# One order of attention steps for another on TensorE, ScalarE and VectorE, in a two-layer hybrid encoder

## The chip, the core and the metric

The kernel runs on one core of a Trainium2 chip. The metric is the device time of one execution in microseconds, the median of the runs shown. A core has engines with instruction queues of their own: TensorE (PE in the profile, its weight loads PEld), VectorE (DVE), ScalarE (ACT), GpSimd (POOL) and SyncE (SP, which only issues DMAs here). Each engine executes its queue strictly in order, and the engines wait for one another on semaphores. An instruction that waits holds up everything behind it on its engine.

## The reference, cut to what matters

Two layers act on 1024 prompt tokens and on 8 sample requests of 16 tokens each, so on 9 tiles of 128 tokens (8 of the prompt, 1 of the samples). A layer modulates and normalises its input, applies one input projection (1024 to 2752 columns), runs three head groups (a gated convolution, latent attention, local attention with sinks), and closes with one output projection (1024 to 1024) and a gated residual. The change is about the latent attention, which is this in the reference:

```
s = (einsum('bqhd,bkhd->bhqk', q_nope, k_nope) + einsum('bqhd,bkd->bhqk', q_rope, k_rope)) * MLA_SCALE
s = where(mask, s, NEG)
p = softmax(s, axis=-1)
o = einsum('bhqk,bkhd->bqhd', p, v)
out_mla = o * silu(m_g)
```

The mask is causal by chunks of 64 for the prompt. The sample requests attend to 512 cached positions and to their own 16 tokens.

## The kernel before, in words

Everything is written by hand for each engine (functions under `@block.tensor`, `@block.scalar`, `@block.vector`, `@block.sync`). A layer runs in three parts: the chunks of the input projection (L949, each a sum of three products of high and low parts of the operands), then the attention stage that this document is about, then the output projection (L949 again). The local attention and the convolution run inside the chunks.

The attention stage handles groups in the order prompt tile 2, 0, 1, 3, samples 0, prompt 4, samples 1, prompt 5, samples 2, prompt 6, samples 3, prompt 7 (`ORDER`). A prompt group has four jobs (one a head, numbered through: 36 jobs in all) and one unit for every key tile that it sees (44 units). Four sample pairs are groups of one job and two units. The steps are these, by their letters in the order strings:

- r `rope` and l `latent` on TensorE (q_rope L1295, q_latent L1307) make the rotary and the latent queries, six and twelve times. ScalarE turns the halves of each rope result (four copies, L1616), VectorE combines them (three instructions, L2083). Latent results are copied out of PSUM by ScalarE (even numbers, L1740) or VectorE (odd numbers, L2086). Eight steps of this kind share four PSUM banks, bank after bank (`RING`).
- k, q, z split keys and queries into high and low parts on ScalarE and VectorE, for prompt tiles from 3 on.
- s `scores` on TensorE (L1343, L1356, L1366), x `maxima` on VectorE (L2282), e `exp` on ScalarE (L1749), n `norm` on VectorE (reciprocal L2296 and scaling L2085).
- t `turn` transposes the probabilities of one unit on TensorE (L1390, L1387), c `copy` brings them to SBUF, alternately by ScalarE (L1838) and VectorE (L2086), w `weigh` multiplies them with the values (L1403, L1407, L1410).
- o `out` (ScalarE, L1759, L1765) copies a finished group, for samples by way of d `drain` (ScalarE, L1775) and a `back` (TensorE, L1416); u `up` projects it on TensorE (L1429), and VectorE gates it.
- m `mod` and its `modT` (f) are rows of the modulation that the gate and the next layer need (TensorE L940 and L1462, VectorE copies between). There are twelve in the first layer and four in the last. Their weights come by DMA into two slots, and a slot is loaded again when its row has been multiplied.
- v `weights` and h `half` on ScalarE and VectorE prepare the output projection: v splits the first output weights (L1611), h the mixed activations (L1818, L1977). b `samples` and g `fill` are small preparations for the sample groups on VectorE.

Three strings fix in which order each of the three engines issues these steps, the same for both layers. `steps` turns a string into a list, and each next letter of a kind takes the next number of its kind, so the numbers of one kind never change places:

```
done = [(LETTERS[c], todo[LETTERS[c]].pop(0)) for c in order]
```

The waits belong to the steps, and go with them wherever they stand. Those that the text needs:

```
if m == 0:                                                   # q_latent, L1301
    pe.wait_ge(mq_l.sem, mq_l.at(lane.layer, 2))
pe.wait_ge(expd.sem, expd.at(lane.layer, BANKS_FREE[j] + 1)) # scores: its bank is read
pe.wait_ge(pt_c[COPIER[n]].sem, pt_c[COPIER[n]].at(lane.layer, COPIES[n]))   # weigh: turned and copied
act.wait_ge(w_in[s].sem, w_in[s].at(lane.layer, count))      # weights (split_w): DMA landed
act.wait_ge(pv.sem, pv.at(lane.layer, g["units"][-1] + 1))   # drain
pe.wait_ge(own_out.sem, own_out.at(lane.layer, i + 1))       # back: after drain
```

`mq_l` tells that VectorE has written the low part of the combined query weights (`mq_lo`, L2220), which it does right before the attention stage, after ScalarE's high part (`mq_hi`, L1729). A `turn` waits that the copy two units earlier is done and, at the first unit of a group, that the group's last `norm` is done. A first `weigh` of a group waits for the `out` of the group before it. SyncE's order of loads is worked out from the places of `mod` and of the samples' last `weigh` in TensorE's order.

Of the kernel before, what the change touches and what calls it, by code (L numbers as in the profile page):

```python
# [172 lines left out]
for _j in range(NJOBS):  # L173
# [12 lines left out]
               m="mod", f="modT", k="keys", q="query", z="stack", b="samples", v="weights", h="half",  # L186
               g="fill", a="back", d="drain")
TENSOR_ORDER = (
    "rrrrlllllllslsrsrslslslslsssstmtwftwsssmtwfssmtwftuwsmtwftwtwssmtwstuwstwfsstwtuaswtwmtwfstwmtwfssmtwstuwsatwftwstws"
    "twstwmtwstwtuwfsasmtwtwstwtwtwtwftwtwmtwtuatwwftwmtwtuwtwftwuw")  # L190
SCALAR_ORDER = (
    "rrrlrlklleqerzreelkeelqeeceeceeoeeqcoeecozcezeeceoqeecdzoececeoqezceedoceceecoceedoececechcocdocvvccho")
VECTOR_ORDER = (
    "rrlrrllkxlnxqnxrxrxxnlxnlxxkxnmcnfnnxxnnnnmcxfxbmxfgnxnunncmqcxfqxnxmcnxungnxcfnxqxncunxmcnfxmgcnfxqnmxxcunnxfcnxgnc"
    "xnxcmxcunnfxxmncnxcncfhcmcufcvmvcufcuh")

def steps(order, latents, copies):
# [2344 lines left out]
```

## Time and profile before

| what | us |
|---|---|
| median of 3 runs | 1180.49 (1180.04 to 1180.88) |
| the profiled execution's own time | 1182.32 |
| its span, first to last instruction | 1179.2 |
| attention stage of layer 0 in the trace, first rope matmul to first output product | 341.2 to 504.4 |
| attention stage of layer 1 | 909.6 to 1061.3 |

The profile describes one execution. Its span lies 3.1 us inside that execution's own time, and that time is 1.8 us above the median of the unprofiled runs. Matmuls overlap, so their listed durations are modelled and run past the start of the next one; what a step takes of TensorE is best read from start to start.

### The profile page before, as it was taken

How to read it: one execution, taken by the hardware profiler on the slowest of the kernel's cores; microseconds unless marked ns; L12 is line 12 of the kernel's file. 1: busy time of each engine (PE TensorE's matmuls, PEld its weight loads, DVE VectorE, ACT ScalarE, POOL GpSimd, SP SyncE). 2: the span in 40 equal slices, each digit the busy share in tenths (PEclk: the TensorE clock that was granted, in tenths of full speed). 3: DMA queues.
4: the chain of work that ended last, by engine and by line, in shares of the span. 5: the costliest groups of instructions: out<-in, count | busy, mean ns of one | idle time of the engine just before them, and what ended most of it. 6: DMA issues, size and time to landing. Idle time of an engine off the chain costs nothing.

```text
span 1179.2 us, 17991 instructions
## 1 busy us (share of the span) xinstructions
PE 1147.8 (97%) x7220; PEld 1027.3 (87%) x7220; DVE 620.3 (53%) x1064; ACT 465.7 (39%) x843; POOL 60.8 (5%) x46
## 2 busy tenths in 40 slices
PE   5999999999999999999999999999999999999996
PEld 5799999999996666699999999999999766769996
DVE  4842323336368876662385233333554888666135
ACT  4832323222266553441265223422224755454122
POOL 1000001000000000002120000100000000000211
PEclk8999999999999999999999999999999999999998
DMA  9621211111224442383131211111202361106003
GB/s 344 246 76 36 65 42 52 37 36 32 66 85 161 144 145 89 98 310 116 42 112 37 76 36 36 53 37 40 64 14 94 114 199 46 45 31 238 1 28 134
DMA packets 68796, 107.70 MB, mean 91 GB/s; under 512 B 3952, under 2 KB 59376, under 8 KB 66416
## 3 DMA queue, kind: packets, MB, share of 16 engines
q1 hardware_dynamic: 68720, 106.67, 26.9%
q8 instruction: 50, 0.82, 0.3%
q14 instruction: 26, 0.21, 0.1%
HBM read 93.91 MB, written 11.70 MB: 90 GB/s over the span
## 4 chain that ended last, share of the span: by engine, by line
PE 89%; DVE 7%; ACT 3%; DMA 1%; issue 1%; POOL 0%; POOLq 0%; SPq 0%; DVEq 0%; ACTq 0%
PE psum L949 57%; PE psum L1356 6%; PE psum L1410 5%; PE psum L1390 3%; PE psum L940 1%; DVE h_lo L1977 1%; ACT rot L1616 1%; PE psum L1429 1%; PE psum L1344 1%; DVE w_lo L2083 1%; PE psum L1307 1%; PE psum L1343 1%; PE psum L1192 1%; PE psum L1366 1%; PE psum L1371 1%; PE psum L1226 1%
## 5 line engine op out<-in xcount | busy, mean ns | idle before, releaser
L949 PE MATMUL psum<-h_hi,w_hi 128*128 128x384 f32 x1392 | 472.4, 339 | 3.4 <-DVE x L2084 1.7
L949 PE MATMUL psum<-h_lo,w_hi 128*128 128x384 f32 x1392 | 465.3, 334 | 0.0
L949 PE MATMUL psum<-h_hi,w_lo 128*128 128x384 f32 x1392 | 465.3, 334 | 0.0
L949 PEld LDWEIGHTS psum<-h_hi,w_hi 128*128 128x128 f32 x1392 | 261.3, 188 | 9.6 <-issue 7.2
L949 PEld LDWEIGHTS psum<-h_hi,w_lo 128*128 128x128 f32 x1392 | 261.5, 188 | 0.5 <-issue 0.5
L949 PEld LDWEIGHTS psum<-h_lo,w_hi 128*128 128x128 f32 x1392 | 261.3, 188 | 0.0
L2083 DVE TENSOR_TENSOR w_lo<-raw,w_hi 128x1024 fp32r<-128x1024 f32 x61 | 77.3, 1268 | 185.9 <-ACT w_hi L1611 185.3
L1611 ACT ACTIVATE w_hi<-raw 128x1024 fp32r<-128x1024 f32 (+1 forms) x62 | 65.3, 1054 | 227.9 <-PE psum L949 144.2
L1410 PE MATMUL psum<-pT,ckv 128*128 128x512 f32 x144 | 74.0, 599 | 0.8 <-ACT oL_s L1765 0.8
L1676 ACT ACTIVATE probs_p<-psum,nmax 128x128 f32<-128x128 f32 (+1 forms) x72 | 25.2, 362 | 117.8 <-DVE esink L2083 117.8
L783 POOL TENSOR_TENSOR sq_a<-sq_a,sq_a 128x768 f32<-128x768 f32 x12 | 22.1, 1841 | 724.8 <-ACT sq_a L1514 724.8
L2084 DVE SCALAR_TENSOR_TENSOR x<-psum,mod,x 128x768 f32<-128x768 f32 (+1 forms) x32 | 24.0, 751 | 66.2 <-PE psum L949 65.4
L2282 DVE TENSOR_REDUCE smax<-psum 128x1 f32<-128x640 f32 (+7 forms) x72 | 55.1, 765 | 2.5
L1749 ACT ACTIVATE probs_lo<-psum,nmax,q_scale 128x384 f32<-128x384 f32 (+7 forms) x52 | 41.3, 795 | 36.1 <-DVE nmax L2085 18.1
L1616 ACT ACTIVATE rot<-psum 32x384 f32<-32x384 f32 (+1 forms) x72 | 50.3, 698 | 3.3 <-PE psum L1295 1.0
L1514 ACT ACTIVATE sq_a<-x 128x768 f32<-128x768 f32 x16 | 13.5, 846 | 87.1 <-DVE x L2084 87.1
L2084 DVE SCALAR_TENSOR_TENSOR mix<-psum,mix 64x256 f32<-64x256 f32 (+1 forms) x54 | 27.6, 512 | 35.0 <-PE psum L1192 21.1
L1838 ACT ACTIVATE pT<-psum 128x512 f32<-128x512 f32 (+1 forms) x44 | 25.0, 568 | 51.1 <-issue 28.2
L1390 PEld LDWEIGHTS psum<-ident,probs_lo 128*128 128x128 f32 x216 | 26.1, 144 | 18.5 <-issue 17.8
L1390 PE MATMUL psum<-ident,probs_lo 128*128 128x128 f32 x216 | 36.8, 279 | 0.0
L2086 DVE COPY pT<-psum 128x512 f32<-128x512 f32 (+1 forms) x44 | 28.8, 656 | 11.8 <-PE psum L1390 9.9
L1356 PE MATMUL psum<-ckv_hi,qa_hi 128*128 128x512 f32 (+1 forms) x72 | 33.4, 464 | 0.1
(255 smaller groups left out, 1463.5 us busy)
## 6 DMA issues: line engine op xcount, KB each, us to landing
raw<-in_w_in SPq DMA_DIRECT2D x18, 1024.0 KB, 5.4
raw<-in_w_mod SPq DMA_DIRECT2D x15, 1024.0 KB, 5.1
first_mod<-in_w_mod_first SPq DMA_DIRECT2D x8, 1024.0 KB, 14.9
raw<-in_w_out SPq DMA_DIRECT2D x10, 768.0 KB, 5.8
tab<-in_c_rope SPq DMA_DIRECT2D x6, 1152.0 KB, 5.0
x<-in_xT SPq DMA_DIRECT2D x3, 1536.0 KB, 9.8
x<-in_xT SPq DMA_DIRECT2D x2, 2304.0 KB, 11.7
x<-x_scratch SPq DMA_DIRECT2D x2, 2304.0 KB, 10.5
```

Source lines behind the costliest of these rows:

```text
L949: mm = pe.matmul(psum[:, bank, 0:BLK], w_[:, k, :], h[:, k, blk(n)], start=(k == 0 and i == 0), stop=(k == KD - 1 and i == 2))
L1356: mm = pe.matmul(to, q, k[:, a:b], start=(n == 0), stop=(n == 4))
L1390: mm = pe.transpose(out[:, tile(h)], probs(g["jobs"][h])[:, tile(i)], ident[:])
L1410: mm = pe.matmul(psum[:, 6, :], ckv[:, g["keys"][i], :], pT[:, n % 3, :], start=(i == 0), stop=last_one)
L1611: lane.link(act.activation(view(w_hi[w_slot(c)]), src, ACT.Copy), hi_w)
L1616: ins = act.activation(pick(rot[a:a + 32, :]), src[b:b + 32], ACT.Copy)
L1676: act.activation(probs_p[t % 2][:, h, 0:w], local_s[:, h // 2, P * (h % 2):P * (h % 2) + w], ACT.Exp, bias=nmax[:, s, h:h + 1], scale=SWA_ ...
L1749: lane.link(act.activation(as_scores(j, p_view(j)), s_view(j), ACT.Exp, bias=nmax[:, s, 0:1], scale=scale, accum_out=psum_p[:, s, 0:1]), expd)
L2083: tt = lambda *a, sig=None: lane.link(dve.tensor_tensor(*a), sig)
L2084: stt = lambda *a, sig=None: lane.link(dve.scalar_tensor_tensor(*a), sig)
L2086: cp = lambda *a, sig=None: lane.link(dve.tensor_copy(*a), sig)
L2282: lane.link(dve.tensor_reduce(smax[:, s, 0:1], s_view(j), AX.XY if even_banks(j) else AX.X, ALU.max))
```

## The change

The three strings are replaced. Every letter occurs as often as before, so the same 178 steps on TensorE, 102 on ScalarE and 154 on VectorE are issued, each with its operations, buffers and waits; only their order within each engine differs. The places that the text speaks of:

- TensorE begins with rope 0, latent 0, rope 1, rope 2, four latents, rope 3 (before: four ropes, then seven latents). Scores 0 to 3 then come in a row, after eight latents and five ropes.
- Turns and weighs come in pairs more often (`ttww`), and a weigh stands further behind its turn.
- VectorE takes maxima 8 to 11 later among the norms; `half` 0 moves to near its end.
- ScalarE's first `weights` step, which stood after `drain` 3, `out` 10 and the copy of unit 38, now stands before these three, right after the copy of unit 36.
- SyncE's order of loads, worked out from the new places, is the same list as before in both layers.

```diff
--- before.py
+++ after.py
@@ -186,14 +186,13 @@
                m="mod", f="modT", k="keys", q="query", z="stack", b="samples", v="weights", h="half",
                g="fill", a="back", d="drain")
 TENSOR_ORDER = (
-    "rrrrlllllllslsrsrslslslslsssstmtwftwsssmtwfssmtwftuwsmtwftwtwssmtwstuwstwfsstwtuaswtwmtwfstwmtwfssmtwstuwsatwftwstws"
-    "twstwmtwstwtuwfsasmtwtwstwtwtwtwftwtwmtwtuatwwftwmtwtuwtwftwuw")
+    "rlrrllllrlllrssssrllssllssmstsftstswmstswwfssmttfwsusmwstwfttswmttwuswtfwswuswtsatsttwwmstwtsftmwsfwmtstwwtusastfwwt"
+    "twwwsmtstwusttfwwstaswtwwtmwtfwmtwtwtuwttwtfatmtwwwtutwwftwwuw")
 SCALAR_ORDER = (
-    "rrrlrlklleqerzreelkeelqeeceeceeoeeqcoeecozcezeeceoqeecdzoececeoqezceedoceceecoceedoececechcocdocvvccho")
+    "rrlrlkrlrelqerezeellkeeecceqeeeeoeeoezceeqcocecezeoeqedcozceeqeceoceedcoeczceeceoedocecechoccvdcocvcho")
 VECTOR_ORDER = (
-    "rrlrrllkxlnxqnxrxrxxnlxnlxxkxnmcnfnnxxnnnnmcxfxbmxfgnxnunncmqcxfqxnxmcnxungnxcfnxqxncunxmcnfxmgcnfxqnmxxcunnxfcnxgnc"
-    "xnxcmxcunnfxxmncnxcncfhcmcufcvmvcufcuh")
-
+    "rrlrllrklxxrqxxrnxllnnxnxxmnnxkncfnxnxxmnxnxnfbcmxfgxqxunnxnncmqcxfnxmncgnuxcfnxnuxqxcxcmnnngxncfmxqnfcxmxcuxfnnxcgm"
+    "cxnxnuncxnfncxxncmnfcmncucfvmccuvcfhuh")
```

## Rows read from the trace of the kernel before

**Rows 1.** The page, its first part: busy time, share of the span, instructions of each engine

```profile
PE 1147.8 (97%) x7220; PEld 1027.3 (87%) x7220; DVE 620.3 (53%) x1064; ACT 465.7 (39%) x843; POOL 60.8 (5%) x46
```

**Rows 2.** Busy time of the engines by stretch, in the attention stages; columns in the first line

```profile
core 0: us, PE busy (x) PEld busy (x) DVE busy (x) ACT busy (x) POOL busy (x), PEclk, DMA share, GB/s
...
425.00:450.00 25.00, 24.81 (x178) 17.09 (x171) 16.91 (x40) 11.88 (x24) 0.00 (x0) 1.00 0.54 180
450.00:475.00 25.00, 24.64 (x161) 16.78 (x160) 14.65 (x33) 9.21 (x18) 0.00 (x0) 1.00 0.14 44
475.00:504.00 29.00, 28.51 (x183) 18.79 (x182) 17.22 (x28) 13.40 (x20) 0.00 (x0) 1.00 0.41 128
341.20:504.40 163.20, 161.24 (x1019) 111.41 (x1018) 121.86 (x284) 87.31 (x176) 0.00 (x0) 1.00 0.40 129
...
909.60:1061.30 151.70, 149.36 (x859) 104.73 (x858) 117.04 (x268) 87.36 (x176) 0.00 (x0) 1.00 0.26 85
...
993.00:1018.00 25.00, 24.81 (x144) 18.35 (x143) 16.97 (x40) 13.00 (x27) 0.00 (x0) 1.00 0.16 53
...
1043.00:1061.00 18.00, 16.85 (x101) 11.18 (x100) 9.79 (x12) 9.16 (x13) 0.00 (x0) 1.00 0.14 43
```

**Rows 3.** Timeline of TensorE, start of layer 0's attention: start, us, engine, line, what [idle before]

```profile
341.17 0.42 PE L1295 MATMUL psum<-cq_hi,w_uqr_hi 128*128 128x384 f32 x1
...
345.42 0.33 PE L1307 MATMUL psum<-cq_hi,mq_hi 128*128 128x384 f32 x1
...
353.95 0.88 PE L1343 MATMUL psum<-ckvT,qa 128*128 128x384 f32 x2 [0.69 <-DVE qa L2086]
```

**Rows 4.** Timeline of VectorE and ScalarE in the same stretch

```profile
342.37 1.42 DVE L2083 TENSOR_TENSOR mq_lo<-psum,mq_hi 128x512 fp32r<-128x512 f32 x2
...
346.99 0.56 DVE L2083 TENSOR_TENSOR qr<-psum,tab 128x384 f32<-128x384 f32 x1
...
354.44 1.36 DVE L2083 TENSOR_TENSOR kr_lo<-krT,kr_hi 128x1152 fp32r<-128x1152 f32 x1
...
342.63 6.16 ACT L1616 ACTIVATE rot<-psum 32x384 f32<-32x384 f32 x12 [0.52 <-PE psum L1295]
```

**Rows 5.** VectorE to the end of its `samples` step: the stretch's busy time, the last instructions

```profile
355.80:390.06 34.26, 34.26 (x188) 22.64 (x188) 29.24 (x91) 21.83 (x52) 0.00 (x0) 1.00 0.51 170
...
389.44 0.62 DVE L2086 COPY qas<-qa 128x256 f32<-128x256 f32 x2
```

**Rows 6.** Timeline of TensorE: the turn that follows scores 19 in layer 0

```profile
408.78 0.27 PE L1387 MATMUL psum<-ident,probs_s 128*128 128x128 f32 x1
```

**Rows 7.** Timeline of TensorE: transposes, weighs and scores of layer 0 and layer 1

```profile
446.01 0.38 PE L1390 MATMUL psum<-ident,probs_hi 128*128 128x128 f32 x2
446.59 1.12 PE L1410 MATMUL psum<-pT,ckv 128*128 128x512 f32 x2 [0.19 <-ACT oL_s L1765]
...
973.50 0.38 PE L1390 MATMUL psum<-ident,probs_hi 128*128 128x128 f32 x2
973.72 1.02 PE L1410 MATMUL psum<-pT,ckv 128*128 128x512 f32 x2
974.82 0.41 PE L1356 MATMUL psum<-ckv_hi,qa_hi 128*128 128x320 f32 x1
...
1047.45 1.09 PE L1407 MATMUL psum<-ckv_c,pT 128*64 128x128 f32 x16 [0.66 <-DVE pT L2086]
```

**Rows 8.** Timelines of TensorE and ScalarE: the turn right behind `mod` 10, `weights` 0 and 1

```profile
487.96 0.44 PE L1390 MATMUL psum<-ident,probs_lo 128*128 128x128 f32 x2
...
494.33 2.15 ACT L1611 ACTIVATE w_hi<-raw 128x1024 fp32r<-128x1024 f32 x2 [1.90 <-DMA raw<-in_w_out]
```

**Rows 9.** TensorE's longest wait, and granted clock (PEclk) in stretches near the kernel's start

```profile
PE psum L887 <- ACT sq L1497: 10.6, 1, 10.6
...
20.00:27.00 7.00, 7.00 (x49) 5.33 (x53) 6.00 (x5) 0.84 (x2) 2.30 (x1) 0.52 1.05 392
...
34.00:60.00 26.00, 24.34 (x197) 20.13 (x190) 23.24 (x34) 22.27 (x33) 0.00 (x0) 1.00 0.55 205
```

## The prediction

> **What bounds the kernel now.** I read the page first: TensorE is busy for 97% of the span, VectorE for 53% [rows 1]. So only what TensorE waits for can be won, and since every step stays, nothing is won outside the two attention stages. The busy times by stretch come next. In layer 0's stage TensorE is busy for 161.24 of 163.20 us, in layer 1's for 149.36 of 151.70 [rows 2]. The idle parts, 1.96 and 2.34 us, are what the view shows of the prize. The timeline shows that it is more: a weigh that waited for `out` begins 0.58 us after the last transpose before it, one that didn't wait 0.21 later [rows 7]. So 0.37 us was lost and 0.19 is shown, because a matmul's modelled end runs on into the wait. I count late starts at twice the idle shown, some 8 us in both stages, and no order can win more.
>
> The last thing to see is VectorE. From 355.80 (the end of the first key split [rows 4]) to 390.06 (the end of `samples`) it is busy for 29.24 of 34.26 us with some hundred instructions, so that little but the short gaps between them is left, while TensorE has no idle time at all [rows 5]. In that stretch the two engines are bound together. Later VectorE has room (16.91 of 25.00 us, and less [rows 2]).
>
> **The change, part by part.** No instruction is added or removed, and SyncE's list of loads stays as it is. So all is in the waits. I walked the new lists by hand through this stage, with each step's length as the timeline has it from start to start, and 0.1 to 0.3 us from one engine's end to the other's start.
>
> *The beginning, both layers.* Latent 0 becomes TensorE's second step. Rope 0 ends near 342.2 (four ropes take 4.25 us [rows 3]), but `mq_lo`, which latent 0 waits for, ends at 343.79 [rows 4]. Before, three ropes covered this. TensorE waits 1.7 us, and rope 1 is queued behind the wait: it ends at 346.0. ScalarE, which needs 2.05 us a rope [rows 4], starts rope 1's copies at 346.3 where it had gone straight on at 344.7, and VectorE starts rope 1 at 348.45 instead of 346.99 [rows 4]. Rope 3 now comes after five latents, so VectorE is through with it only at 356.6. Scores 0 wait for that and begin at 356.7, before at 353.95 [rows 3]. TensorE has done one rope and one latent more by then (2.1 us), so it is only 0.7 behind. VectorE ends its first key split at 357.96, 2.15 behind.
>
> *The stretch that VectorE fills.* By the end of copy 3 VectorE has done, after the change, the very set of steps that it has done by 390.06 before. Its backlog begins 2.15 us later, and it waits 0.7 for TensorE in it, where before it waited 1.3. Added up from its steps, the set ends at 391.0; from the old stretch it is 391.6 (355.80 + 2.15 + 34.26 - 1.3 + 0.7). Turn 5 needs copy 3, and TensorE could be there at 390.2. It waits 0.9, then 0.2 to 0.4 each at scores 16 (the fill), scores 17 (the query split), turn 6 (norm 15) and weigh 5 (copy 5). By my walk weigh 6 ends at 407.1. Before, scores 19 end at 408.78 [rows 6], and take away what stands before them there but not in the new order, weighs 7 and 8, `mod` 4 and turn 9 (3.15 us by their starts), the same work is done at 405.6. So layer 0 loses 1.5 us up to here: bounds 0 (VectorE makes up its lag in the gaps) and 3.1 (the 1.6 us of the beginning kept, and the five waits after it twice). I take 1.5, since VectorE's rows leave it little room. In layer 1 the old order lost 0.6 more just before this place (the scores behind a weigh begin 1.10 us after it [rows 7], where 0.46 is usual), so the loss there is 0.9.
>
> *The rest of the stage.* Here the new order is better. Transposes stand two and more steps ahead of their weighs, `drain` and `back` have several steps of TensorE before the weigh that needs them, and the late starts of [rows 7] have no place left in my walk. The idle time after 407 is 1.04 us in layer 0 (0.19 + 0.36 + 0.49 [rows 2]) and 1.34 in layer 1 (0.19 + 1.15 [rows 2]); twice that is 2.1 and 2.7. Lower bound 1.04 and 1.34, upper these; I take the upper, since I find no wait that keeps its place.
>
> *New waits there.* ScalarE's `weights` 0 now stands ahead of `drain` 3, copy 38 and `out` 10. In layer 0 its weights are loaded once `mod` 10 is done: 487.96 to 494.33 in the old trace, 6.37 us, harmless then, since ScalarE had nothing urgent behind it [rows 8]. After the change TensorE has 6.5 us of steps between `mod` 10 and `back` 3, but ScalarE needs 6.37 + 1.08 (half of 2.15 [rows 8]) + 0.4 for the drain: `back` 3 waits some 1.5 us. VectorE's half of the weights slips with it, with 2 us to spare before turn 41. In layer 1 the weights are there long before, and only the split itself delays the drain: 0.5. Small waits that the walk finds elsewhere (`mod` 7, turn 27, weigh 33) come to 0.8 and 0.4. The `half` 0 of VectorE ends some 0.5 us before the first output product needs it, so that costs nothing; if the cover goes, the product waits one for one.
>
> **The sum.** Layer 0: +1.5 - 2.1 + 1.5 + 0.8 = +1.7. Layer 1: +0.9 - 2.7 + 0.5 + 0.4 = -0.9. Together +0.8 us against the profiled execution's own 1182.32. The change is carried over to the median, 1.8 us lower: 1180.49 + 0.8, rounded to **1181.2 us**. A measurement of this kernel can tell about 0.2%, 2.4 us, from no change; the forecast is **no change that can be told**, chance 0.44.
>
> **Rivals.** *VectorE makes it up* (faster, 0.29). If the lag is gone by copy 3, which then ends by 390.2, turn 5 and the four steps after it don't wait: 2.2 us less in each layer, 1181.2 - 4.4 = 1176.8. For it: VectorE waited 1.3 us in the old stretch, and the hand-over times that I put between the engines may be too long. Against it: 29.24 us of instructions in 34.26 with their gaps [rows 5].
>
> *VectorE's backlog comes through whole* (slower, 0.22). Place: copy 3 in front of turn 5. It decides if copy 3 ends later than 391.6. The 2.15 us and the waits for TensorE that now stand inside the backlog (`mod` 1 and 2, maxima 1) then reach turn 5, scores 16 and 17, turn 6 and weigh 5 one for one, 1.6 us more in each layer: 1181.2 + 3.2 = 1184.4. For it: the five steps follow within 12 us, and each has a VectorE step right before it. Against it: TensorE does scores early in the new order and has 2 us in hand at 377.
>
> *The clock* (slower, 0.05). A wait of 10.6 us near the start is followed by a stretch at a granted clock of 0.52, which is the lower of the two levels, 1.2 GHz, and from 34 us on it is at the upper, 2.4 GHz [rows 9], through waits of up to 0.69 us [rows 3]. The new wait of 1.7 lies between. If it lowers the clock for the 7 us of that stretch, half of them is lost, 3.5 us, and in two layers 7: 1188. The Trainium skill, in "TensorE: Matmul & The Clock Gate", Part 1, says that the array's clock is gated to half after an idle time; by that rule it would be the 1188, if the wait is long enough; the trace agrees on the drop after 10.6 us and on none after 0.69. Both ends are far off, and 1.7 is nearer to the row without a drop.
>
> That the change does nothing at all to the order can't be, but that it moves waits about with no net effect is within the forecast.
>
> **The numbers.** The forecast's own cases run from 1178.5 (first stretch 0.5 a layer) to 1183. The range goes down to the faster rival and up past the slower one with the load's landing a microsecond later, **1176.5 to 1185.5**; the clock's case and a gain of both bounds stay outside. Faster 0.29, same 0.44, slower 0.27 (0.22 + 0.05).
>
> **What would show it.** Right: TensorE idle for 1.5 us and more in front of the first latent (L1307), with VectorE's `mq_lo` as releaser; scores 0 near 356.7; copy 3 near 391; layer 0's stage about 165 us long and layer 1's below 151.7; an idle stretch in front of L1416 in layer 0 alone, behind a ScalarE wait for w_out's DMA. Wrong: scores 0 at 354 or earlier (the first term falls), idle time at other weighs after 407 (the gain falls), a granted clock below 1.00 in either stage, or a changed length outside the two stages, where nothing should move.

## The result, and the profile after

The changed kernel takes 1184.91 us (median of 20 runs, 1182.93 to 1187.99) beside 1181.15 us for the kernel before (20 runs on the same chip, 1179.31 to 1184.38). The ratio is 1.0028, 95% interval 1.0021 to 1.0036: slower by 3.3 us, a little more than the 0.2% (2.4 us) that the prediction took as the least that can be told from no change. The profiled execution took 1186.08 us, its span is 1183.2 us. One execution of e9 below (1421.69 us, at a granted clock of 0.75) ran in a slower state of the chip and is left out of its ratio.

From L196 on, the lines of the changed kernel have numbers one lower than before (L1307 is now L1306). First the page, part 1, and then the busy time by stretch, with the two attention stages, the two parts of layer 0's stage up to and behind weigh 6, and a stretch around the wait at `back` 3:

```profile
PE 1148.5 (97%) x7220; PEld 1027.7 (87%) x7220; DVE 620.0 (52%) x1064; ACT 465.3 (39%) x843; POOL 60.8 (5%) x46
```

```profile
core 0: us, PE busy (x) PEld busy (x) DVE busy (x) ACT busy (x) POOL busy (x), PEclk, DMA share, GB/s
341.63:507.85 166.22, 161.93 (x1019) 111.53 (x1018) 121.69 (x284) 87.26 (x176) 0.00 (x0) 1.00 0.39 126
913.06:1065.47 152.41, 149.42 (x860) 104.82 (x858) 116.97 (x268) 87.27 (x176) 0.00 (x0) 1.00 0.25 81
...
341.63:408.16 66.53, 63.72 (x363) 45.16 (x361) 57.13 (x147) 41.77 (x91) 0.00 (x0) 1.00 0.42 139
408.16:507.85 99.69, 98.21 (x658) 66.36 (x657) 64.55 (x138) 45.49 (x85) 0.00 (x0) 1.00 0.37 117
...
487.50:493.70 6.20, 6.20 (x50) 4.67 (x51) 4.11 (x7) 2.95 (x4) 0.00 (x0) 1.00 0.66 202
493.70:496.50 2.80, 1.53 (x17) 1.27 (x19) 1.33 (x2) 2.22 (x4) 0.00 (x0) 1.00 0.00 0
```

The work is the same [rows 1]. Layer 0's stage is 166.22 us long where it was 163.18, layer 1's 152.41 where it was 151.70 (a stage runs from its first rope matmul to its first output product; compare [rows 2]). That is 3.75 of the span's 4.0 us. The rest is no part of the change: layer 0's stage starts 0.46 later, and in the thirteen traces of this study that start lies anywhere between 340.1 and 343.9 us, whatever the order of the steps, while the stretch between the stages is 405.2 to 405.3 us long in all thirteen and the one behind them 117.3 to 118.4. That start goes with TensorE's clock at the kernel's beginning. There are three rows of transposes there (L886, before L887); some follow one another at 0.21 us, the lower level of the clock (1.2 GHz), and some at 0.11, the upper (2.4 GHz). The stage starts at 340.1 to 340.4 where 18 of these distances are long, at 340.9 to 341.6 where 22 to 24 are, and at 343.7 to 343.9 where all 38 are (e1, e8, e10). So below the **lengths of the two stages** are the fine measure, and the ratio of the runs, which carries the scatter of that start, is the coarse one.

TensorE's waits in layer 0's stage, then in layer 1's (total, times, longest):

```profile
PE psum L1306 <- DVE mq_lo L2082: 1.4, 1, 1.4
PE psum L1415 <- ACT o_rows L1774: 1.3, 1, 1.3
PE psum L1389 <- DVE pT L2085: 0.7, 1, 0.7
PE psum L939 <- DVE mod L2082: 0.2, 1, 0.2
PE psum L1461 <- DVE modrow L2085: 0.2, 1, 0.2
PE psum L1389 <- DVE probs_lo L2084: 0.2, 1, 0.2
...
PE psum L1306 <- DVE mq_lo L2082: 1.4, 1, 1.4
PE psum L1389 <- DVE pT L2085: 0.7, 1, 0.7
PE psum L1389 <- DVE probs_lo L2084: 0.2, 1, 0.2
PE psum L1461 <- DVE modrow L2085: 0.2, 1, 0.2
PE psum L1415 <- ACT o_rows L1774: 0.2, 1, 0.2
```

Three new waits stand out: latent 0 (L1306), turn 5 (L1389, for copy 3) and `back` 3 (L1415). The timeline of TensorE shows them in layer 0, the last three instructions of rope 0 first:

```profile
342.24 0.33 PE L1294 MATMUL psum<-cq_hi,w_uqr_hi 128*128 128x384 f32 x1
342.41 0.33 PE L1294 MATMUL psum<-cq_hi,w_uqr_lo 128*128 128x384 f32 x1
342.58 0.34 PE L1294 MATMUL psum<-cq_lo,w_uqr_hi 128*128 128x384 f32 x1
344.30 0.44 PE L1306 MATMUL psum<-cq_hi,mq_hi 128*128 128x384 f32 x1 [1.38 <-DVE mq_lo L2082]
...
345.46 0.33 PE L1294 MATMUL psum<-cq_hi,w_uqr_hi 128*128 128x384 f32 x1
...
357.03 0.91 PE L1342 MATMUL psum<-ckvT,qa 128*128 128x384 f32 x2
...
390.99 0.66 PE L1389 MATMUL psum<-ident,probs_lo 128*128 128x128 f32 x4
392.39 0.66 PE L1389 MATMUL psum<-ident,probs_lo 128*128 128x128 f32 x4 [0.75 <-DVE pT L2085]
...
493.92 0.51 PE L1461 MATMUL psum<-pick,modrow 128*128 128x9 f32 x4
495.69 0.33 PE L1415 MATMUL psum<-ident,o_rows 128*128 128x128 f32 x1 [1.27 <-ACT o_rows L1774]
```

And VectorE in the same trace: `mq_lo`, rope 1's first instruction, the end of the first key split, `samples`, copy 3:

```profile
342.83 1.42 DVE L2082 TENSOR_TENSOR mq_lo<-psum,mq_hi 128x512 fp32r<-128x512 f32 x2
...
348.87 0.56 DVE L2082 TENSOR_TENSOR qr<-psum,tab 128x384 f32<-128x384 f32 x1 [1.46 <-ACT rot L1615]
...
357.01 1.36 DVE L2082 TENSOR_TENSOR kr_lo<-krT,kr_hi 128x1152 fp32r<-128x1152 f32 x1
...
389.97 0.99 DVE L2264 COPY qrs<-qr 64x128 f32<-64x128 f32 x4
390.99 0.62 DVE L2085 COPY qas<-qa 128x256 f32<-128x256 f32 x2
391.65 0.69 DVE L2085 COPY pT<-psum 128x512 f32<-128x512 f32 x1
```

The reader is to see two things. VectorE's chain is 2.1 us behind that of [rows 4] at the key split (357.01 - 0.46 against 354.44), and copy 3 comes last of a row of instructions without a gap, right behind `samples`. Second, the idle time in brackets is less than what is lost. Latent 0 starts 2.67 us after rope 0, which takes 1.04 elsewhere: 1.63 late, 1.38 shown; turn 5 is 0.97 late, 0.75 shown. Where this text says "late", it is that: start to start, less the shortest length that a step of the same kind with the same kind behind it has in the traces. A tenth of a microsecond hangs on which steps are taken as alike.

### The profile page after: what moved, and what is told of

Its sections match the earlier page's. It is cut to its first block, busy times and chain, and to the rows that moved or that the text cites. A ratio compares the mean times of both kernels' runs of the same rounds, so it can differ in the third digit from the quotient of the medians.

```text
span 1183.2 us, 17991 instructions
## 1 busy us (share of the span) xinstructions
PE 1148.5 (97%) x7220; PEld 1027.7 (87%) x7220; DVE 620.0 (52%) x1064; ACT 465.3 (39%) x843; POOL 60.8 (5%) x46
## 4 chain that ended last, share of the span: by engine, by line
PE 86%; DVE 9%; ACT 2%; issue 1%; DMA 1%; POOL 0%; SPq 0%; POOLq 0%; DVEq 0%; ACTq 0%
PE psum L948 57%; PE psum L1409 5%; PE psum L1355 5%; PE psum L1389 2%; PE psum L1306 1%; DVE h_lo L1976 1%; PE psum L1428 1%; PE psum L939 1%; DVE w_lo L2082 1%; PE psum L1191 1%; DVE probs_lo L2084 1%; PE psum L1365 1%; PE psum L1370 1%; DVE smax L2281 1%; PE psum L1225 1%
## 5 line engine op out<-in xcount | busy, mean ns | idle before, releaser
L1513 ACT ACTIVATE sq_a<-x 128x768 f32<-128x768 f32 x16 | 13.5, 846 | 86.4 <-DVE x L2083 86.4
L1389 PEld LDWEIGHTS psum<-ident,probs_lo 128*128 128x128 f32 x216 | 25.5, 142 | 16.2 <-issue 13.0
L1389 PE MATMUL psum<-ident,probs_lo 128*128 128x128 f32 x216 | 36.0, 278 | 1.9 <-DVE pT L2085 1.5
L1409 PEld LDWEIGHTS psum<-pT,ckv 128*128 128x128 f32 x144 | 23.7, 190 | 13.6 <-issue 11.0
```

The source lines that it names most:

```text
L1389: mm = pe.transpose(out[:, tile(h)], probs(g["jobs"][h])[:, tile(i)], ident[:])
L1409: mm = pe.matmul(psum[:, 6, :], ckv[:, g["keys"][i], :], pT[:, n % 3, :], start=(i == 0), stop=last_one)
```

## The experiments

All eleven change only the three lists of letters. Lengths of the stages are from each kernel's one trace, in us; parts of a stage that an edit doesn't touch agree between traces to some 0.03 us. Ratios are from 12 runs of each kernel (20 of the changed one, 7 of e11) against the kernel before, run beside it.

| kernel | layer 0 | layer 1 | both, against before | ratio to before (95%) |
|---|---|---|---|---|
| before | 163.18 | 151.70 | | |
| changed | 166.22 | 152.41 | +3.75 | 1.0028 (1.0021 to 1.0036) |
| e1 latent 0 later | 164.51 | 150.84 | +0.47 | 1.0001 (0.999 to 1.0012) |
| e2 weights later | 164.82 | 152.92 | +2.86 | 1.0019 (1.0007 to 1.0031) |
| e3 both | 163.24 | 151.33 | -0.31 | 0.9992 (0.998 to 1.0005) |
| e4 before, latent 0 second | 164.75 | 153.30 | +3.17 | 1.0031 (1.002 to 1.0042) |
| e5 = e3, copy 3 first | 163.19 | 151.30 | -0.39 | 0.9996 (0.9984 to 1.0008) |
| e6 = e3, VectorE's weights later | 163.20 | 150.76 | -0.92 | 0.999 (0.9981 to 0.9999) |
| e7 = e3, latent 0 third | 163.60 | 151.71 | +0.43 | 1.0003 (0.9993 to 1.0014) |
| e8 old head, new tail | 164.12 | 151.90 | +1.14 | 1.0012 (1.0001 to 1.0024) |
| e9 = e8, seam moved | 163.93 | 151.59 | +0.64 | 1.0011 (0.9998 to 1.0023) |
| e10 = e9, fill 1 as before | 162.14 | 150.47 | -2.27 | 0.9992 (0.9981 to 1.0002) |
| e11 = e10, norm 30 first | 161.74 | 150.01 | -3.13 | 0.9968 (0.9956 to 0.998) |

### e1: the wait at the start taken away

TensorE's beginning `rlrr` becomes `rrrl`: latent 0 stands behind rope 2.

```
-    "rlrrllllrlllrssssrllssllssmstsftstswmstswwfssmttfwsusmwstwfttswmttwuswtfwswuswtsatsttwwmstwtsftmwsfwmtstwwtusastfwwt"
+    "rrrlllllrlllrssssrllssllssmstsftstswmstswwfssmttfwsusmwstwfttswmttwuswtfwswuswtsatsttwwmstwtsftmwsfwmtstwwtusastfwwt"
```

> Changed kernel, with latent 0 put back behind rope 2 on TensorE, nothing else. Theory (the 1.63 us wait for mq_lo at the start is the seed of the loss: it makes the ropes late, VectorE's backlog starts late, and the lag comes out at turn 5, scores 16 and 17, turn 6 and weigh 5): scores 0 move from 15.4 us after the first rope to about 13.8, the wait at turn 5 (0.97 us) goes to 0.3 or less, and each layer's stage is 1.0 to 2.2 us shorter, 2 to 4.4 us in all. Rival (the loss is in the later order, norms and maxima shuffled against the scores, and VectorE's gaps would have taken up the late start): scores 0 move as said, but turn 5 waits as before and the time is within 0.8 us of the changed kernel.

The stages are 1.71 and 1.57 us shorter, inside what the theory gave. Of its reasons one half falls. Turn 5 in this trace, on TensorE's timeline:

```profile
391.53 0.66 PE L1389 MATMUL psum<-ident,probs_lo 128*128 128x128 f32 x4
392.93 0.66 PE L1389 MATMUL psum<-ident,probs_lo 128*128 128x128 f32 x4 [0.75 <-DVE pT L2085]
```

It waits exactly as in the changed kernel, 0.75 shown and 0.97 late. Counted from the first rope, scores 0 begin at 13.80 us (changed: 15.40), turn 5 at 49.18 (50.76), weigh 6 at 64.46 (66.03): everything has moved by 1.6 us and nothing else has changed. The wait at the start doesn't come out again at turn 5; it is lost where it stands, and turn 5's wait is another loss beside it.

### e2: ScalarE's weights moved back

Near the end of ScalarE's list `vdco` becomes `dcov`.

```
-    "rrlrlkrlrelqerezeellkeeecceqeeeeoeeoezceeqcocecezeoeqedcozceeqeceoceedcoeczceeceoedocecechoccvdcocvcho")
+    "rrlrlkrlrelqerezeellkeeecceqeeeeoeeoezceeqcocecezeoeqedcozceeqeceoceedcoeczceeceoedocecechoccdcovcvcho")
```

> Changed kernel, with ScalarE's weights 0 put back behind out 10 (drain 3, copy 38 and out 10 come first), nothing else. Theory (back 3 waits for drain 3, which is queued behind weights 0, which waits for the load of w_out): the waits of 1.41 us (layer 0) and 0.40 us (layer 1) at back 3 go, and the time falls by 1.8 us, all of it after 487 us in layer 0 and in the last 12 us of layer 1's stage. Rival (the end of the stage is set by the output weights or by VectorE's half anyway): back 3 no longer waits, but the first output product or turn 41 does, and the time falls by less than 0.5 us.

Layer 0 as the theory said: 1.40 us shorter. Layer 1 against it: 0.51 us longer, since `back` 3 is still 0.15 late where it was 0.40, and turns 40 and 41 are now 0.20 and 0.47 late. By the runs the gain is 0.09% or about 1 us, and the two intervals overlap. What waits in layer 1 is seen in e3, which has the same edit.

### e3: both edits

> Changed kernel with both edits, latent 0 behind rope 2 and weights 0 behind out 10. If the two losses are separate, the gains add: 3.8 to 6 us less than the changed kernel, which is level with the kernel before or up to 2.5 us below it. If they share their cover (the later one hides what the earlier one costs), the sum is short of that by the 1.4 us of back 3.

The edits are those of e1 and e2 together. Their gains, 3.28 and 0.89 us, add up to 4.17; measured are 4.06. They are separate losses, and without them the changed order is level with the old one. What is left of e2's loss is in the timelines near the end of layer 1's stage, VectorE's and then TensorE's:

```profile
1050.94 1.23 DVE L2082 TENSOR_TENSOR w_lo<-raw,w_hi 128x1024 fp32r<-128x1024 f32 x1 [3.21 <-ACT w_hi L1610]
1052.20 0.69 DVE L2085 COPY pT<-psum 128x512 f32<-128x512 f32 x1
```

```profile
1052.94 0.44 PE L1389 MATMUL psum<-ident,probs_lo 128*128 128x128 f32 x2 [0.30 <-DVE pT L2085]
```

VectorE's own `weights` 0 needs ScalarE's and stood still for 3.21 us, with copy 39 queued behind it, and turn 41 on TensorE waits for that copy, 0.47 us late.

### e4: the same step moved in the kernel before

```
-    "rrrrlllllllslsrsrslslslslsssstmtwftwsssmtwfssmtwftuwsmtwftwtwssmtwstuwstwfsstwtuaswtwmtwfstwmtwfssmtwstuwsatwftwstws"
+    "rlrrrllllllslsrsrslslslslsssstmtwftwsssmtwfssmtwftuwsmtwftwtwssmtwstuwstwfsstwtuaswtwmtwfstwmtwfssmtwstuwsatwftwstws"
```

> Kernel before, with latent 0 put in TensorE's second place, nothing else. Theory: the same wait of 1.6 us for mq_lo, and all of it or more reaches the stage's end, since VectorE fills the stretch up to samples: 1.5 to 2.5 us per layer, 3 to 5 us over the kernel before, so that this one step is worth the whole difference of the two kernels. Rival (VectorE's gaps take it up): below 1 us in both layers together.

The theory holds: 1.57 and 1.60 us longer. The wait is 1.38 us shown, as in the changed kernel, and weigh 6 comes 1.58 us later than before. So this one letter costs 3.2 us in the old order, as against 3.3 in the new one (e1), and the whole change costs 3.75. In the old order scores 0 wait 0.97 us for VectorE, and with latent 0 moved they wait 0.97 still: the wait behind takes up nothing of the one ahead of it.

### e5: copy 3 ahead of samples

On VectorE `bc` becomes `cb`.

```
-    "rrlrllrklxxrqxxrnxllnnxnxxmnnxkncfnxnxxmnxnxnfbcmxfgxqxunnxnncmqcxfnxmncgnuxcfnxnuxqxcxcmnnngxncfmxqnfcxmxcuxfnnxcgm"
+    "rrlrllrklxxrqxxrnxllnnxnxxmnnxkncfnxnxxmnxnxnfcbmxfgxqxunnxnncmqcxfnxmncgnuxcfnxnuxqxcxcmnnngxncfmxqnfcxmxcuxfnnxcgm"
```

> The kernel of e3 (both edits), and on VectorE copy 3 ahead of samples 0, nothing else. Turn 5 waits 0.97 us for copy 3, which stands behind the 1.6 us of samples; put first, copy 3 ends at about 387.7 where it ended at 389.3. Theory (VectorE has no gaps from 357 to 401 us, so that a wait taken away here only moves to the next step that VectorE has to end for TensorE): the wait at turn 5 goes, and modT 2 and scores 16 (the fill) wait as much more; weigh 6 starts within 0.3 us of 64.47 after the first rope and the time is within 0.8 us of e3. Rival (samples ahead of copy 3 is a plain mistake in the order): weigh 6 starts 0.8 to 1.0 us earlier and the time is 1.6 to 2 us below e3.

The theory holds to a few hundredths: weigh 6 starts at 64.45 us after the first rope. Turn 5 is on time, and the next step pays (TensorE's timeline, turns 4 and 5 in one row, then modT 2):

```profile
387.86 1.09 PE L1389 MATMUL psum<-ident,probs_lo 128*128 128x128 f32 x8
389.81 0.58 PE L1461 MATMUL psum<-pick,modrow 128*128 128x9 f32 x4 [0.86 <-DVE modrow L2085]
```

It starts 1.02 us late, where turn 5 was 0.97 late. From 383 to 401 us VectorE's timeline in this trace shows no wait, so its steps decide when TensorE goes on, in whichever order they stand.

### e6: VectorE's weights behind copy 39

On VectorE `vmc` becomes `mcv`.

```
-    "cxnxnuncxnfncxxncmnfcmncucfvmccuvcfhuh")
+    "cxnxnuncxnfncxxncmnfcmncucfmcvcuvcfhuh")
```

> The kernel of e3, and on VectorE weights 0 behind copy 39, nothing else. With ScalarE's weights 0 moved back, VectorE's weights 0 (which needs it) held up copy 39, and turn 41 waited 0.47 us in layer 1. Theory: that wait and the 0.2 us in front of turn 40 go, layer 1's stage falls from 151.3 to about 150.7, layer 0's stays at 163.2: 0.6 us in all. Rival (the end is set by the halves or up 10): no change.

Layer 1 falls by 0.57 us and layer 0 stays, as the theory said. Of its reasons one doesn't hold: the late start of 0.20 in front of turn 40 stays, only that of 0.47 at turn 41 goes.

### e7: a third of the wait, and rope 1 not late

TensorE's beginning `rrrl` becomes `rrlr`.

```
-    "rrrlllllrlllrssssrllssllssmstsftstswmstswwfssmttfwsusmwstwfttswmttwuswtfwswuswtsatsttwwmstwtsftmwsfwmtstwwtusastfwwt"
+    "rrlrllllrlllrssssrllssllssmstsftstswmstswwfssmttfwsusmwstwfttswmttwuswtfwswuswtsatsttwwmstwtsftmwsfwmtstwwtusastfwwt"
```

> The kernel of e3, with latent 0 in TensorE's third place (behind rope 1 instead of behind rope 2). TensorE then waits some 0.55 us for mq_lo, but rope 1, which ScalarE and VectorE need first, isn't late. Theory A (the wait counts by what it makes late for VectorE; a TensorE that is late by itself is covered, since it waits for VectorE at turn 5 anyway): turn 5's wait falls by about what latent 0 waits, weigh 6 starts within 0.2 us of e3's 64.47, no change of the time. Theory B (whatever TensorE waits at the start is lost whole, since TensorE has no slack to make it up): weigh 6 starts 0.55 us later, and the time is 1.1 us above e3.

Theory A falls. Latent 0 is 0.50 us late, scores 0 begin 0.40 later than in e3, turn 5 is 0.97 late as ever, weigh 6 begins 0.40 later, and the stages are 0.36 and 0.38 longer. What TensorE loses ahead of the ropes and latents isn't covered by its later waits for VectorE, because VectorE's own work comes out of those ropes, latents and scores and moves with them: its first key split ends 15.57 us after the first rope, in e3 15.17, in the changed kernel 16.74.

### e8, e9, e10: the old order's head with the new order's tail

The old order up to a seam, then the remaining steps as the changed order (with e6's weights) has them. e8 against e6:

```
-    "rrrlllllrlllrssssrllssllssmstsftstswmstswwfssmttfwsusmwstwfttswmttwuswtfwswuswtsatsttwwmstwtsftmwsfwmtstwwtusastfwwt"
+    "rrrrlllllllslsrsrslslslslsssstmtwftwsssmtwfssmtwftuwsmtwftwsstsmttwuswtfwswuswtsatsttwwmstwtsftmwsfwmtstwwtusastfwwt"
-    "rrlrlkrlrelqerezeellkeeecceqeeeeoeeoezceeqcocecezeoeqedcozceeqeceoceedcoeczceeceoedocecechoccdcovcvcho")
+    "rrrlrlklleqerzreelkeelqeeceeceeoeeqcoeecozeececezeoeqedcozceeqeceoceedcoeczceeceoedocecechoccdcovcvcho")
-    "rrlrllrklxxrqxxrnxllnnxnxxmnnxkncfnxnxxmnxnxnfbcmxfgxqxunnxnncmqcxfnxmncgnuxcfnxnuxqxcxcmnnngxncfmxqnfcxmxcuxfnnxcgm"
+    "rrlrrllkxlnxqnxrxrxxnlxnlxxkxnmcnfnnxxnnnnmcxfxbmxfgnxnunncmqcxfqxxnxmncgnuxcfnxnuxqxcxcmnnngxncfmxqnfcxmxcuxfnnxcgm"
```

> The orders of the kernel before up to weigh 6 on TensorE, stack 4 on ScalarE and query 5 on VectorE, then the remaining steps in the changed kernel's order, with both weights moved as in e6. Theory (the changed order loses at the beginning and wins after it): layer 0's stage is about 162.3 us and layer 1's about 150.3, 2 us below e3 and 2.3 us below the kernel before (ratio 0.998). Rival (the gain after weigh 6 is only the other face of the loss before it, work done earlier): 163.2 and 151, level with the kernel before.

Neither figure came: the seam cost more than the head brought. Up to weigh 6 the stage is the old one to 0.02 us, then scores 17 start 0.71 us late and scores 19 over a microsecond (ScalarE's exp of scores 17, which empties the bank, came only after a maximum that stood behind a query split). That says nothing yet of head and tail. e9 moves the seam to scores 19:

```
-    "rrrrlllllllslsrsrslslslslsssstmtwftwsssmtwfssmtwftuwsmtwftwsstsmttwuswtfwswuswtsatsttwwmstwtsftmwsfwmtstwwtusastfwwt"
+    "rrrrlllllllslsrsrslslslslsssstmtwftwsssmtwfssmtwftuwsmtwftwtwssmtwstustfwswuswtsatsttwwmstwtsftmwsfwmtstwwtusastfwwt"
-    "rrrlrlklleqerzreelkeelqeeceeceeoeeqcoeecozeececezeoeqedcozceeqeceoceedcoeczceeceoedocecechoccdcovcvcho")
+    "rrrlrlklleqerzreelkeelqeeceeceeoeeqcoeecozcezeeceeoeqedcozceeqeceoceedcoeczceeceoedocecechoccdcovcvcho")
-    "rrlrrllkxlnxqnxrxrxxnlxnlxxkxnmcnfnnxxnnnnmcxfxbmxfgnxnunncmqcxfqxxnxmncgnuxcfnxnuxqxcxcmnnngxncfmxqnfcxmxcuxfnnxcgm"
+    "rrlrrllkxlnxqnxrxrxxnlxnlxxkxnmcnfnnxxnnnnmcxfxbmxfgnxnunncmqcxfqxnxmcnxgnuxcfnxnuxqxcxcmnnngxncfmxqnfcxmxcuxfnnxcgm"
```

> The orders of the kernel before up to scores 19 on TensorE, exp 19 on ScalarE and maxima 19 on VectorE, then the remaining steps in the changed kernel's order with both weights moved as in e6. In e8 the seam itself cost 2 us in each layer (scores 17 and 19 waited for a query split and an exp that stood too late). Here each engine goes on with the old order until scores 19, and the seam should cost nothing. Theory: layer 0's stage is about 162.2 us (1.0 below e6), layer 1's about 150.3 (0.4 below e6), ratio to the kernel before 0.998. Rival (the gain after weigh 6 is the other face of the loss before it): 163.2 and 150.8 or more, ratio 0.999 or above.

Again the numbers are the rival's, and again the trace names the seam, not the tail. VectorE behind the seam:

```profile
409.79 0.21 DVE L2084 TENSOR_SCALAR nmax<-smax,q_scale 128x1 f32<-128x1 f32 x1
411.24 0.17 DVE L2305 MEMSET psum<- 128x128 f32 x1 [1.23 <-ACT probs_lo L1748]
411.44 0.16 DVE L2295 RECIPROCAL rinv<-psum_p 128x1 f32<-128x1 f32 x1
411.64 0.55 DVE L2084 TENSOR_SCALAR probs_lo<-probs_lo,rinv 128x640 f32<-128x640 f32 x1
412.22 0.69 DVE L2083 SCALAR_TENSOR_TENSOR mix<-psum,mix 128x512 f32<-128x512 f32 x1
```

`fill` 1 (the memset) waits 1.23 us for an exp, and `up` 1 (the last row) is queued behind it, though it was ready; modT 4 on TensorE needs the bank that `up` 1 empties and waits for 1.5 us. In layer 1, which has no modT 4, weigh 10 is 1.26 us late in its place. e10 takes `up` 1, norm 18 and `fill` 1 in the old order:

```
-    "rrlrrllkxlnxqnxrxrxxnlxnlxxkxnmcnfnnxxnnnnmcxfxbmxfgnxnunncmqcxfqxnxmcnxgnuxcfnxnuxqxcxcmnnngxncfmxqnfcxmxcuxfnnxcgm"
+    "rrlrrllkxlnxqnxrxrxxnlxnlxxkxnmcnfnnxxnnnnmcxfxbmxfgnxnunncmqcxfqxnxmcnxungxcfnxnuxqxcxcmnnngxncfmxqnfcxmxcuxfnnxcgm"
```

> The kernel of e9, with VectorE keeping the old order two steps longer, through up 1, norm 18 and fill 1 (in e9 fill 1 came first and waited 1.23 us for an exp, with up 1 queued behind it, and modT 4 on TensorE waited 1.6 us for up 1). Theory (the old order's head and the new order's tail can both be had): the wait at modT 4 and the one at scores 21 in layer 1 go, layer 0's stage is 162.2 to 162.4 us (e6: 163.2), layer 1's about 150.3 (e6: 150.8), ratio 0.998. Rival (the two don't fit together: what the old head has ahead in TensorE's steps it lacks in VectorE's): another wait opens within the next 10 us, the stages are 163 and 150.8 or longer, ratio 0.999 or above.

Now the theory holds: 162.14 and 150.47. The ratio of the runs, 0.9992 (0.9981 to 1.0002), is above the 0.9981 that the stages give, which lies at the very end of its interval; by the runs alone e10 can't be told from the kernel before. Three letters on one queue (`gnu`, now `ung`) were worth 2.9 us of the stages.

### e11: a wait taken away where VectorE has gaps

On VectorE `un` becomes `nu`.

```
-    "cxnxnuncxnfncxxncmnfcmncucfmcvcuvcfhuh")
+    "cxnxnnucxnfncxxncmnfcmncucfmcvcuvcfhuh")
```

> The kernel of e10, and on VectorE norm 30 ahead of up 5, nothing else. In e10 turn 27 starts 0.37 us late in both layers, because norm 30 (0.85 us) stands behind up 5 (0.72 us), which nothing waits for yet. Here VectorE has gaps (1.2 us right behind norm 30), unlike the stretch of e5. Theory: in a stretch where VectorE has gaps a wait that is taken away stays away; both stages are 0.3 to 0.4 us shorter, 161.8 and 150.1. Rival (it moves on as in e5): modT 8 or scores 34 wait as much, stages 162.1 and 150.5 as in e10.

The stages are 0.40 and 0.46 us shorter, and the ratio is 0.9968 (0.9956 to 0.998): by seven runs this version is 0.3% faster than the kernel before. Against the changed kernel it wasn't run; the two ratios give 0.6% (0.9968 / 1.0028 = 0.994). TensorE at turn 27, in e10 and then in e11 (last matmul of scores 33, then turns 27 and 28):

```profile
470.02 0.39 PE L1355 MATMUL psum<-kr_lo,qst 128*128 128x512 f32 x1
470.62 1.06 PE L1389 MATMUL psum<-ident,probs_lo 128*128 128x128 f32 x8 [0.22 <-DVE probs_lo L2084]
```

```profile
467.71 0.39 PE L1355 MATMUL psum<-kr_lo,qst 128*128 128x512 f32 x1
467.94 1.03 PE L1389 MATMUL psum<-ident,probs_lo 128*128 128x128 f32 x8
```

The distance is 0.60 us in the one and 0.23 in the other. VectorE in e10, the end of norm 30 and what follows it:

```profile
469.79 0.69 DVE L2084 TENSOR_SCALAR probs_lo<-probs_lo,rinv 128x896 f32<-128x896 f32 x1
471.69 0.69 DVE L2085 COPY pT<-psum 128x512 f32<-128x512 f32 x1 [1.22 <-PE psum L1389]
```

e5 and e11 are the same kind of edit, two neighbours on VectorE exchanged so that the one that TensorE waits for comes first. What was expected to tell them apart, and agrees with both, is whether VectorE has a gap behind the place. It is one case of each.

## Where the prediction was right and where it was wrong

The time, 1184.91 us, lies inside the stated range, near its upper end. The forecast within it was no change, +0.8 us; it came out slower, 3.3 us by the runs and 3.75 by the stages, by the prediction's own measure (2.4 us) a change that can be told. Of its signs, the idle time in front of latent 0 (1.5 us and more) is 1.38, layer 0's stage (about 165 us) came out at 166.22, and layer 1's, which was to fall below 151.7, rose to 152.41.

**The beginning** was read rightly as far as the walk went. Latent 0 is 1.63 us late (1.7 said), scores 0 begin at 356.6 on the old clock (356.7 said), the first key split ends at 357.9 (357.96), turn 5 is 0.97 late (0.9). TensorE has a dozen small late starts of 0.07 to 0.3 us between scores 8 and modT 3, about 1.5 us together, that were not in the walk; those before turn 5 come to nearly 1 us, and copy 3 ends at 391.9 (391.0 to 391.6 said). That the one comes of the other is not shown.

**The stretch that VectorE fills** is the step that failed. It put down 1.5 and 0.9 us for everything up to weigh 6, and argued that the waits at turn 5 and the four steps after it were the form in which the late start would reach TensorE. The waits came about as said (turn 5 0.97 us, scores 16 0.25, scores 17 0.48), but e1 shows that they are there without the late start, and e1 and e4 that the late start is lost nearly whole, 1.6 us a layer. On top of it the new head has its own cost: e6 and e10 have the same tail, and the old head is 1.06 and 0.29 us shorter. So the term is 2.7 and 1.9 instead of 1.5 and 0.9, which is 2.2 of the 2.95 us that the sum was short. That layer 1 would lose about 0.6 less of it was right (0.77).

The same is seen where two kernels have issued the same set of steps on TensorE. In layer 0 the changed kernel is 0.64 us behind the one before at scores 15, 1.86 at turn 5 (in the old order that place is weigh 3), 2.08 at scores 16 (`up` 0) and 2.78 at `up` 2 (scores 22). And without the late start (e6 against e10) the new head is 0.94 ahead at scores 15, 0.29 behind at turn 5 and 1.03 behind at turn 11: what TensorE has done early is gone where VectorE has no gap. Which of the new head's steps on VectorE cost this was not tested, beyond e5.

The subtraction that set the old order's place is also off: weighs 7 and 8, `mod` 4 and turn 9 take 2.41 us by their starts in the trace before, not 3.15, so by its own walk the term would have been 0.7.

**The rest of the stage.** A gain was right, its size was not. e10 has the old head and the new tail with its waits mended, and is 1.04 and 1.23 us shorter than before; the sum had 2.1 - 0.8 and 2.7 - 0.4 for the same, 1.3 us more in all. Twice the idle shown of the old order is no measure of what a new one can win: the new tail has late starts of its own (in e10 turn 27 with 0.37 us, scores 25 in layer 1 with 0.26, several of 0.1), of which 0.2 to 0.3 us are shown as idle in each layer.

**The new wait** at `back` 3 was right in place, size and cause: 1.41 and 0.40 us late (1.5 and 0.5 said; by the prediction's own terms, 6.37 + 1.08 + 0.4 - 6.5, it is 1.35). In the stretches above, layer 0's transfers go on until 493.7 us, TensorE has no gap until then, and ScalarE's timeline goes on:

```profile
494.18 1.06 ACT L1610 ACTIVATE w_hi<-raw 128x1024 fp32r<-128x1024 f32 x1 [1.47 <-PE psum L1389]
495.27 0.37 ACT L1774 ACTIVATE o_rows<-psum,rinv 128x128 f32<-128x128 f32 x1
```

The bracket names TensorE, but ScalarE had been done with the copy before since 492.72 and `weights` 0 needs nothing of TensorE but its load's place: SyncE issues that load at 487.5, behind `mod` 10, and `weights` 0 starts half a microsecond after the last transfer, as it did before (transfers to 494.0 at the latest, `weights` 0 at 494.33 [rows 8]). The drain (`o_rows`) follows it, and `back` 3 begins at 495.69. That the drain is late for `weights` 0 is shown by e2. That moving it back hurts VectorE's half in layer 1 was not foreseen. With both halves moved (e6 against e1) the stages are 1.31 and 0.08 us shorter, so in layer 1 the wait was worth next to nothing: other late starts take its place. This term of the sum was 0.6 us too large. So the 2.95 us are 2.2 from the stretch that VectorE fills and 1.3 from the rest of the stage, less 0.6 from here.

**The rivals.** That VectorE makes the late start up is excluded by e1, e4 and e7. That its backlog comes through whole was the outcome, 1184.4 against 1184.9: its condition, copy 3 later than 391.6, was met by 0.3 us, and its price, 1.6 us a layer, is what e1 and e4 measure. Its way there is not: the 1.6 us are lost at latent 0 itself, not through the five waits. And that its sum comes so near is in part luck: its first stretch, 5.6 us in both layers, is 1.0 too large and the new wait 0.6, and the gain of the rest, 1.3 too large, makes up for most of that. The clock played no part: in both stages it was granted at 1.00, the upper level, through an idle time of 1.38 us. The trace before could have said so. Its row of 34 to 60 us at 1.00 [rows 9] holds a wait of 1.55 us that ends at 38.77 us (L967), longer than the 0.69 that the prediction went by. And the row of 20 to 27 us at 0.52 isn't the stretch behind the wait of 10.6 us, which ends at 10.55: behind that, transposes are 0.21 us apart up to 13.5 us, the lower level, and 0.11 from there on, the upper. Three more stretches of that trace, with the columns as above:

```profile
14.00:20.00 6.00, 4.56 (x39) 4.18 (x38) 3.63 (x5) 4.66 (x4) 2.23 (x1) 1.00 1.05 405
...
27.00:30.50 3.50, 3.50 (x35) 3.01 (x28) 0.54 (x3) 1.62 (x3) 0.85 (x1) 0.98 0.99 410
30.50:34.00 3.50, 3.50 (x32) 2.13 (x34) 3.17 (x3) 3.40 (x6) 0.00 (x0) 0.51 1.04 431
```

The fall at 30.5 us comes with no idle time of TensorE shown since 20 us, so what brings the clock down there stays open; no wait of the attention stages does. The Trainium skill, in "TensorE: Matmul & The Clock Gate", Part 1, has the clock at half after idle time that is long enough. The lower level behind 10.6 us and no fall behind 1.38 and 1.55 agree with that.

**Its own cases.** The low case of the forecast, 1178.5 with 0.5 us a layer in the first stretch, doesn't follow from the sum, which gives 1179.8 for that.

## What to carry to other kernels

A wait in front of the steps from which a stage's whole chain descends was lost nearly whole here (1.63 us late cost 1.57 to 1.71, 0.50 cost 0.36 to 0.38); work done earlier by one engine was no credit against it where the engine it feeds has no gap. Before moving a step to take a wait away, see whether the engine that releases it has a gap behind the place: without one the wait moved to the next step (e5), with one it was gone (e11). In two orders that are to be joined, read each queue across the seam for a step that waits with a ready one behind it (e9). And compare two orders where they have done the same set of steps, start to start: that shows where the loss arises, without a model of it.

## What was not expected

Idle time in front of a matmul is short of the late start by some 0.15 to 0.35 us, little more for a long wait than for a short one: 1.38 of 1.63, 1.27 of 1.41, 0.75 of 0.97, 0.22 of 0.37, 0.13 of 0.48 (scores 17, behind `up` 0). It isn't half of it, as the one pair of [rows 7] had suggested, and a late start of about 0.1 shows no idle time at all. In the first 66.53 us of layer 0's stage the view shows 2.81 us idle, while the late starts add up to between 5 and 7, by which steps are taken as alike.
